# An encoder block on eight cores: stage-1 jobs in a new order, weights by column parts, and several waits and places moved with them

### Which function is being tuned?

```python
a = rmsnorm(h, g_mix);  z = a @ w_in                  # 1024 -> q 512 | k 128 | v 128 | zu 512 | zv 512
attn = windowed_gqa(q, k, v, sink)                    # 128-token blocks, keys of blocks n-1, n, n+1, ALiBi bias
vv = layernorm(gelu(zv), ln_g, ln_b)
sgu = gelu(zu) * (einsum('hts,bnshc->bnthc', w_s, vv) + b_s)      # mixing inside 128-token chunks
h = h + concat(rmsnorm(attn), rmsnorm(sgu)) @ w_out   # 1024 -> 1024
gate, val = split(rmsnorm(h, g_ffn) @ w_up)           # 2 x 2816
h = h + (gelu(dwconv3(gate)) * val) @ w_down          # 2816 -> 1024
h = h + (p @ w_ple_proj) * sigmoid(rmsnorm(h, g_ple) @ w_ple_gate)
return rmsnorm(h, g_final)
```

### What was edited?

The list of stage 1 is written out: a list for the first two pairs (`FIRST`), one for every later pair (`STEADY`), in which the elementwise jobs, loads and stores stand explicitly too, and one for the last block (`LAST`), with the gate and value jobs 0 to 6 of window 0 among it. The input weights come as four tensors (key and value, query, and two halves for the gated unit) in the order of their use. The bias product has 128 rows, zero but for 16, in place of 16. All blocks are turned by DMA; the turned rows and the gelu's output lie where the key, value and query weights were, and the first five rows of the down weights move elsewhere. A down matmul waits for its own column of `uT` instead of for all 22. Banks are chosen by a model of when each comes free, and MIX, RB and T take one bank instead of two.

```diff
+STEADY = [("KV", 0), ("SC", -1, 0), ("SC", -1, 1), ("SC", -1, 2), ("LN_B", -1), ("NORM_ATT", -2), ("MASK", -1, 0), ("MIX", -2), ("RB", 0),
+          ("Q", 0, 0), ("MASK", -1, 1), ("MASK", -1, 2), ("NORM_SGU", -2), ("Q", 0, 1), ("OUT", -3), ("STATS", 1), ("T", -2), ("STORE_H", -3),
+          ("PV", -1), ("LOAD_X", 5), ("OUT", -2), ("NORM_ATT", -1), ("MIX", -1), ("STORE_H", -2), ("SC", 0, 0), ("SC", 0, 1), ("SC", 0, 2),
+          ("MASK", 0, 0), ("NORM_SGU", -1), ("LOAD_X", 6), ("UVZ", 0), ("MASK", 0, 1), ("MASK", 0, 2), ("UVZ", 1), ("LN_A", 0), ("LN_B", 0),
+          ("PV", 0), ("T", -1), ("LN_A", 1)]
+FIRST = [("KV", 0), ("RB", 0), ("Q", 0, 0), ("Q", 0, 1), ("DIAG", 1), ("KV", 1), ("SC", 0, 1), ("SC", 0, 2), ("RB", 1), ("Q", 1, 0), ("MASK", 0, 1),
...
+LAST = [("SC", 31, 0), ("SC", 31, 1), ("NORM_ATT", 30), ("LN_B", 31), ("MASK", 31, 0), ("U", 0, 0), ("MIX", 30), ("MASK", 31, 1), ("NORM_SGU", 30),
+        ("U", 0, 1), ("U_END", 0, 0), ("OUT", 29), ("LOAD_A", 4), ("T", 30), ("STORE_H", 29), ("PV", 31), ("MIX", 31), ("NORM_ATT", 31), ("NORM_SGU", 31),
+        ("U", 0, 2), ("U_END", 0, 1), ("OUT", 30), ("LOAD_UP", 5, 0), ("LOAD_UP", 5, 1), ("LOAD_A", 5), ("U", 0, 3), ("U_END", 0, 2), ("STORE_H", 30),
+        ("U", 0, 4), ("U_END", 0, 3), ("T", 31), ("U", 0, 5), ("U_END", 0, 4), ("OUT", 31), ("U", 0, 6), ("U_END", 0, 5), ("STORE_H", 31),
+        ("LOAD_GFIN",), ("LOAD_DN", 2)]
...
+            if i == NPAIR - 1 and j == ("OUT", -3):
+                put("TURN", 0)
+                put("TURN", 1)
...
 def banks_of(jobs):
-    at, pair = {}, 0
+    at, free, pe, act, dve = {}, [0.0] * 8, 0.0, 0.0, 0.0
...
+        elif name in ("MIX", "RB", "T"):
+            b = min(range(8), key=lambda k: (max(free[k], pe), -free[k ^ 1]))
+        else:
+            b = min(range(0, 8, 2), key=lambda k: max(free[k], free[k + 1]))
...
-    dn = at("dn", 0, [NFC, D], BF16)
+
+    cT_r = [at("cT", 4608 * j, [8, PW + 32], BF16) for j in range(2)]
+    ge_r = [after("ge", [PW], BF16) for _ in range(2)]
+    dn_b = after("dn", [NFC - DNA, D], BF16)
...
-                    pe.matmul(ps(b), bs2x[0:16, :], ind16[0:16, :], start=False, stop=True, skip_group_check=True).then_inc(mix_made)
+                    pe.matmul(ps(b), bs2x, ind16, start=False, stop=True, skip_group_check=True).then_inc(mix_made)
...
-                    q.wait_ge(u_done, NFC * (w + 1))
                     for ci in range(NFC):
-                        q.wait_ge(dn_in[0 if ci < 6 else 1 if ci < 14 else 2], 16)
-                        mm = pe.matmul(ps(b), uT[:, ci, ts], dn[:, ci, half * 512:half * 512 + 512], start=ci == 0, stop=ci == NFC - 1)
+                        q.wait_ge(u_done, NFC * w + ci + 1)
+                        q.wait_ge(dn_in[0 if ci < DNA else 1 if ci < 14 else 2], 16)
+                        mm = pe.matmul(ps(b), uT[:, ci, ts], dn_row(ci)[:, half * 512:half * 512 + 512], start=ci == 0, stop=ci == NFC - 1)
...
                 if name == "SETUP":
+                    for h in range(2):
+                        pool.dma_start(wkv[:, 4 * h:4 * h + 4, :], rows(wkv_d, 4 * h, 4 * h + 4, 256)).then_inc(wkv_in[h], 16)
+                    load_xT(0)
+                    for h in range(2):
+                        pool.dma_start(wq[:, 4 * h:4 * h + 4, :], rows(wq_d, 4 * h, 4 * h + 4, 512)).then_inc(wq_in[h], 16)
...
+                    sp.dma_start(gvec, gvec_d).then_inc(gvec_in, 16)
                     load_x(0)
                     load_x(1)
-                    sp.dma_start(gvec, gvec_d).then_inc(gvec_in, 16)
...
+                    q.wait_ge(wq_in[1], 16)
                     load_x(2)
                     load_x(3)
...
+                    q.wait_ge(wz_in[1], 16)
+                    for n in range(4, 8):
+                        load_x(n)
...
-                elif name == "TURN" and job[1] >= PE_TURNED:
+                elif name == "TURN":
```

More of the change, by code:

```diff
@@ new lines @@
+FIRST = [("KV", 0), ("RB", 0), ("Q", 0, 0), ("Q", 0, 1), ("DIAG", 1), ("KV", 1), ("SC", 0, 1), ("SC", 0, 2), ("RB", 1), ("Q", 1, 0), ("MASK", 0, 1),
+         ("MASK", 0, 2), ("Q", 1, 1), ("STATS", 2), ("PV", 0), ("SC", 1, 0), ("SC", 1, 1), ("SC", 1, 2), ("NORM_ATT", 0), ("MASK", 1, 0),
+         ("MASK", 1, 1), ("MASK", 1, 2), ("SCALE_WZ", 0), ("SCALE_WZ", 1), ("UVZ", 0), ("PV", 1), ("SC", 2, 0), ("SC", 2, 1), ("SC", 2, 2),
+         ("NORM_ATT", 1), ("MASK", 2, 0), ("MASK", 2, 1), ("MASK", 2, 2), ("LN_A", 0), ("UVZ", 1), ("LN_B", 0), ("PV", 2), ("LN_A", 1), ("SETUP_BIAS",),
+         ("LOAD_XT", 2), ("UVZ", 2), ("LN_B", 1), ("MIX", 0), ("NORM_SGU", 0), ("LN_A", 2), ("UVZ", 3), ("MIX", 1), ("NORM_SGU", 1), ("SCALE_WOUT",),
+         ("LN_A", 3), ("LN_B", 2), ("T", 0), ("OUT", 0), ("T", 1), ("STORE_H", 0), ("LOAD_X", 8), ("LOAD_XT", 3)]
@@ L48, in group_of @@
+U_BEFORE = 7
 def group_of(ci):
@@ L66, in put @@
         name, n = job[0], job[1] if len(job) > 1 else None
[L67 to L80, removed]
+        if name == "P3":
             later(1, "SQ_OUT", n)
@@ L96, in order @@
     put("SETUP")
+    for j in FIRST:
+        put(*j)
     fill = [(gi, part) for gi in range(5) for part in range(2)]
     scales = [(gi, part, k) for gi in range(5) for part in range(2) for k in range(8)]
[L99 to L139, removed]
-                put("SCALE_UP", *scales.pop(0))
@@ new lines, in order @@
+    for i in range(2, NPAIR):
+        if fill:
+            put("LOAD_UP", *fill.pop(0))
+        ready = 80 - 8 * len(fill) - 8
+        for m, j in enumerate(STEADY):
+            at = j[1] + (i if j[0] in ("KV", "RB", "Q", "STATS") else 2 * i)
+            if j[0] in ("SC", "MASK") and j[2] not in keys_of(at):
+                continue
+            if (j[0] == "LOAD_X" and at >= NBLK) or (j[0] == "STATS" and at >= NPAIR):
+                continue
+            put(j[0], at, *j[2:])
+            if m % 5 == 4 and scales and 80 - len(scales) < ready:
+                put("SCALE_UP", *scales.pop(0))
+            if i == NPAIR - 2 and j == ("OUT", -3):
+                put("LOAD_A", 0)
+            if i == NPAIR - 2 and j == ("UVZ", 0):
+                put("LOAD_A", 1)
+            if i == NPAIR - 2 and j == ("UVZ", 1):
+                put("NORM_A", 0)
+            if i == NPAIR - 1 and j == ("NORM_SGU", -2):
+                put("NORM_A", 1)
+                put("LOAD_A", 2)
+                put("LOAD_A", 3)
+            if i == NPAIR - 1 and j == ("OUT", -3):
+                put("TURN", 0)
+                put("TURN", 1)
+            if i == NPAIR - 1 and j == ("OUT", -2):
+                put("NORM_A", 2)
+            if i == NPAIR - 1 and j == ("UVZ", 0):
+                put("NORM_A", 3)
+                put("TURN", 2)
+                put("TURN", 3)
+            if i == NPAIR - 1 and j == ("UVZ", 1):
+                put("LOAD_DN", 0)
+                put("LOAD_DN", 1)
@@ L141, in order @@
         if i + 2 < NPAIR:
             put("LOAD_XT", i + 2)
[L143 to L162, removed]
     while scales:
         put("SCALE_UP", *scales.pop(0))
-    later(3, "LOAD_DN", 2)
+    for j in LAST:
+        put(*j)
     for w in range(NW):
-        for ci in range(2 if w == 0 else 0, NFC):
-            if ci == 4:
+        for ci in range(U_BEFORE if w == 0 else 0, NFC):
+            if ci == (10 if w == 0 else 4):
                 put("LOAD_R", 2 * w)
@@ L213, in order @@
     return jobs
+TAKES = {"KV": 1.75, "RB": 0.22, "Q": 1.75, "SC": 0.25, "PV": 0.75, "UVZ": 3.45, "MIX": 0.45, "T": 0.45, "OUT": 3.45, "U": 1.77, "DN": 4.75,
+         "G": 1.73, "P3": 0.86}
+READS_ACT = {"SC": 1.11, "UVZ": 1.11, "U": 1.0, "G": 1.2}
+READS_DVE = {"KV": 0.7, "RB": 0.42, "Q": 1.22, "PV": 1.2, "MIX": 0.69, "T": 0.68, "OUT": 1.22, "U": 1.5, "DN": 1.22, "P3": 2.2}
+ELSE_ACT = {"NORM_ATT": 0.8, "NORM_SGU": 0.8, "STATS": 2.5}
+ELSE_DVE = {"MASK": 0.76, "LN_A": 1.7, "LN_B": 0.8}
 def banks_of(jobs):
-    at, pair = {}, 0
+    at, free, pe, act, dve = {}, [0.0] * 8, 0.0, 0.0, 0.0
     for j in jobs:
         name = j[0]
[L221 to L229, removed]
+        act += ELSE_ACT.get(name, 0)
+        dve += ELSE_DVE.get(name, 0)
+        if name not in TAKES:
+            continue
+        if name in ("Q", "DN", "G") and j[-1] == 1 and (name, j[1], 0) in at:
+            b = at[name, j[1], 0]
+        elif name in ("MIX", "RB", "T"):
+            b = min(range(8), key=lambda k: (max(free[k], pe), -free[k ^ 1]))
+        else:
+            b = min(range(0, 8, 2), key=lambda k: max(free[k], free[k + 1]))
+        at[j] = b
+        mine = [b] if name in ("MIX", "RB", "T") else [b, b + 1]
+        pe = max([pe] + [free[k] for k in mine if (name, j[1], 0) not in at or j[-1] == 0]) + TAKES[name]
+        done = pe
+        if name in READS_ACT:
+            act = done = max(act, pe) + READS_ACT[name]
+        if name in READS_DVE and not (name in ("Q", "DN") and j[-1] == 0):
+            dve = done = max(dve, done) + READS_DVE[name]
+        for k in mine:
+            free[k] = done
     return at
@@ L254, in build_nc @@
```

(119 more changed lines are left out.)

21 lines of the change are left out of this document (2 added, 19 removed).

### What does the profiler show before the change?

How to read it: one execution, slowest core, us unless ns; L and a number is a source line. 1 busy time by engine, 2 the same in 40 slices (tenths; PEclk the granted TensorE clock), 3 DMA queues, 4 the chain that set the end, 5 groups by cost and what they waited for, 6 DMA issues and landing times.

```text
span 1617.2 us, 33077 instructions; the slowest of 8 cores (1609.9 to 1617.2 us)
## 1 busy us (share of the span) xinstructions
PE 1505.8 (93%) x11136; PEld 993.0 (61%) x11136; DVE 906.1 (56%) x1745; ACT 716.4 (44%) x1308; POOL 421.3 (26%) x800
## 2 busy tenths in 40 slices
PE   4589999999989999999999999999999999999996
PEld 2246556566557758576675857667585766758573
DVE  1467766676656547365463736546373654637364
ACT  2356675666654325243352524334252443425242
POOL 3146776776531101111010111101011110100001
PEclk9799999999999999999999999999999999999998
DMA  9746576653399212223032122403222130312122
GB/s 178 136 92 137 138 170 138 145 138 86 103 199 173 74 45 64 64 52 102 14 95 59 51 64 52 101 15 95 59 51 65 50 102 15 95 33 50 25 52 66
DMA packets 94806, 139.30 MB, mean 86 GB/s; under 512 B 66448, under 2 KB 68656, under 8 KB 92592
## 3 DMA queue, kind: packets, MB, share of 16 engines
q1 hardware_dynamic: 86400, 100.69, 21.2%
q0 software_dynamic: 8240, 36.49, 14.9%
HBM read 124.62 MB, written 33.55 MB: 98 GB/s over the span
## 4 chain that ended last, share of the span: by engine, by line
PE 79%; DVE 7%; issue 5%; DMA 4%; ACT 3%; POOL 1%; DVEq 0%; ACTq 0%; POOLq 0%; SPq 0%
PE ps L621 20%; PE ps L608 15%; PE ps L612 15%; PE ps L583 7%; PE ps L630 6%; PE ps L550 6%; PE ps L510 3%; DMA winb<-w_in_b 3%; DVE t L903 2%; PE ps L525 1%; DMA bs2x<-mT 1%; DVE hR L932 1%; DVE sg L929 1%; PE ps L539 1%; DVE uT L917 1%
## 5 line engine op out<-in xcount | busy, mean ns | idle before, releaser
L608 PE MATMUL ps<-cT,upg 128*128 128x258 bf16 x2816 | 373.3, 273 | 0.0
L612 PE MATMUL ps<-cT,upv 128*128 128x256 bf16 x2816 | 364.0, 272 | 3.6 <-DVE uT L917 3.6
L621 PE MATMUL ps<-dn,uT 128*128 128x512 bf16 x1408 | 325.9, 393 | 37.2 <-DVE uT L917 37.2
L608 PEld LDWEIGHTS ps<-cT,upg 128*128 128x128 bf16 x2816 | 274.3, 97 | 43.2
L612 PEld LDWEIGHTS ps<-cT,upv 128*128 128x128 bf16 x2816 | 272.6, 97 | 42.3 <-issue 7.1
L728 ACT ACTIVATE t<-ps,convp 128x256 f32<-128x256 f32 x352 | 196.1, 561 | 196.1 <-PE ps L608 188.0
L951 POOL TENSOR_SCALAR ss<-ss 128x1 f32<-128x1 f32 (+1 forms) x112 | 21.5, 192 | 993.6 <-ACT sg L754 448.3
L621 PEld LDWEIGHTS ps<-dn,uT 128*128 128x128 bf16 x1408 | 140.8, 101 | 216.0 <-issue 63.6
L903 DVE SCALAR_TENSOR_TENSOR t<-ps,convp,t 128x256 f32<-128x256 f32 x352 | 169.6, 482 | 101.1 <-ACT t L728 100.6
L905 DVE SCALAR_TENSOR_TENSOR t<-ps,convp,t 128x256 f32<-128x256 f32 x352 | 170.3, 484 | 38.0 <-DVE t L903 1.4
L750 ACT ACTIVATE sg<-ps 128x1024 f32<-128x1024 f32 x32 | 32.8, 1024 | 333.1 <-PE ps L630 332.9
(11 more groups left out here) (112 smaller groups left out, 1521.9 us busy)
## 6 DMA issues: line engine op xcount, KB each, us to landing
x<-x SPq DMA_DIRECT2D x32, 512.0 KB, 4.7
hmid<-x SPq DMA_DIRECT2D x32, 512.0 KB, 8.6
hA<-hmid SPq DMA_DIRECT2D x32, 512.0 KB, 4.5
hR<-hmid SPq DMA_DIRECT2D x32, 512.0 KB, 4.7
out<-hR SPq DMA_DIRECT2D x32, 512.0 KB, 3.0
xT<-xT POOLq DMA_DIRECT2D x16, 512.0 KB, 8.6
upg<-w_up POOLq DMA_DIRECT2D x4, 1024.0 KB, 15.3
upv<-w_up POOLq DMA_DIRECT2D x4, 1024.0 KB, 15.7
```

Of the source, the lines that this page charges most:

```text
L608: mm = pe.matmul(ps(b)[:, 0:PW + 2], up[gi, 0][:, k, o:o + 128], cT[:, k, LH - 1:LH + PW + 1], start=k == 0, stop=k == 7)
L612: mm = pe.matmul(ps(b + 1)[:, 0:PW], up[gi, 1][:, k, o:o + 128], cT[:, k, LH:LH + PW], start=k == 0, stop=k == 7)
L621: mm = pe.matmul(ps(b), uT[:, ci, ts], dn[:, ci, half * 512:half * 512 + 512], start=ci == 0, stop=ci == NFC - 1)
```

### What were the times without the change?

| | us |
|---|---|
| time, median of 3 runs | 1618.42 (1618.37 to 1620.94) |
| the profiled execution's own time | 1618.72 |
| its span, slowest core | 1617.2 |
| TensorE (PE) busy | 1505.8 (93%) |
| VectorE (DVE) busy | 906.1 (56%) |
| ScalarE (ACT) busy | 716.4 (44%) |
| GpSimd (POOL) busy | 421.3 (26%) |

### What did the forecast say?

TensorE was taken to bound the kernel; 35 (down waits) + 8 (clock) + 15 (start) + 8 (passage) + 4 (bias product, scores) = 70 us won, so 1548 us, 8 in 10 between 1536 and 1570.

### Did it help?

Run time went up by 3.1%.

The changed kernel is slower: its time is 1.0311 of the time before, 95% interval 1.0281 to 1.0341. Some runs of either kernel were disturbed by a low clock on a whole die; the times and ratios here leave those out, and the changed kernel then takes 1669.25 and 1670.0 us, where 1548 was forecast. The profiled execution took 1669.25 us.

A forecast was written before the change was run, and what follows sets the result against it.

The forecast's parts named there:

- a new order there cannot fill idle time: Stage 1's steady stretch, 110 to 400 us: TensorE is busy 289.50 of 290 us at clock 1.00, so reordering gains nothing there.
- the bias product and the scores: Stage 1's blocks: a shorter bias product, with scores standing together, saves about 4 us over 32 blocks.
- the strongest way to a slower end: New order and modelled banks stall TensorE in most of 16 windows and 14 pairs, some 5 us each: about 1700 us; slower 0.02.
- The start: Kernel start: key and value weights alone start the first product sooner, more products cover the later bias; 15 of 39 us won.
- The down projection's gaps: Stage 2, ahead of the down matmuls: waiting only for their own column removes 35 of 37.2 us of waits.
- the clock: Stage 2, granted clock 0.99 from 560 to 1590 us: if the gaps cause that, about 8 us come back.
- The passage: 400 to 490 us, 7.9 us idle at clock 0.94: seven gate jobs and five turnings off TensorE give perhaps 8 us.
- the turnings taken off TensorE: Passage to stage 2: five turnings leave TensorE, part of the perhaps 8 us won there with seven gate jobs.
- The bias product: Stage 1's bias product may fall from 0.32 to 0.22 us, part of the about 4 us over 32 blocks.

### Why was the prediction wrong?

The forecast was 1548 us, 70 us faster; measured were 1669 us, 51 us slower. Of the 121 us between them 64 lie in the steady pairs of stage 1, 38 at its start and 30 at the passage to stage 2; stage 2 itself gained 12 more than forecast. **The main cause is the new order of the steady pairs**: twelve pairs with the same matmuls took 358.35 us instead of 300.02, with TensorE idle 45.2 us instead of 0.5. With the order of before put back, and everything else left changed, the same pairs took 303.60 us and the kernel 1603.3 us, 66 us less.

**The step that failed** is "a new order there cannot fill idle time", read as if the order could then do no harm beyond a remote chance. TensorE was busy 289.5 of 290 us there: it could not gain, but it could lose, because VectorE, ScalarE and GpSimd worked 186 to 204 us of those 290, and only the order kept their work ahead of TensorE's need. The new order stands three scores in a row, whose banks ScalarE empties at 1.1 us a score, puts the end of a layer norm, which waits for GpSimd, ahead of the attention output on VectorE, and leaves one short product between a transpose and the projection that reads it. The sum counted 4 us as won there, for the bias product and the scores; 60 were lost. The prediction did name this as the strongest way to a slower end, at some 5 us a pair; 4.9 was measured, but no working was given for the size, and the same 5 us that it put on each window of stage 2 did not come. It gave a slower end a chance of 2 in 100 and did not set the new list against the durations of the page, which might have shown the scores meeting full banks. That it blamed the modelled banks as well was wrong: with banks in turn the kernel took 1672.6 us, as slow. Which of the three weighs most was not taken apart.

**The start**: 15 us were counted as won, 22.6 were lost. That the key and value weights come sooner is right (TensorE's waits for the first key product fell from 21.4 to 16.2 us), but the next product then waited 8.3 us for the rows' scale, 0.6 before, and the first query product began at 28.2 us instead of 26.9. What was overlooked is that engines walk one list: ScalarE came to the third pair's statistics at 47.0 us, and those rows are asked for only when the last input weight is in, so it stood 18.6 us, VectorE's masks behind it, and the scaling of weights that had landed at 41.7 us behind the masks. With that one job later the kernel took about 1653 us, 16 less. The second pair's rows, asked for later as well, held the copy of the keys on ScalarE in the same way, and the first scores waited 8.2 us for it.

**The down projection's gaps**: right in kind, too small in size. 35 us of idle time go, as forecast; for the clock 8 us were counted and 20 came, since the same matmuls took 1028.9 us instead of 1048.5. The line that lets a down matmul wait for its own column, alone, in the kernel before, gave 1564 us, 55 less, where 43 were counted. It was the whole change's only gain of size.

**The passage**: 8 us were counted as won, 22.3 were lost. Seven gate jobs did go among the last block. But the turnings taken off TensorE, counted as a gain, put a DMA in the path: the first gated product has to wait until blocks 2 and 3 are turned, the fourth block's DMA took 26.8 us, beside 3.6 MB of down weights, and TensorE stood 10.1 us for a bank behind it. TensorE idled 29.4 us there instead of 10.3; two more waits, of 4.5 and 5.3 us, are for banks of the attention output. Before, the first down weights were asked for 16 us behind the 16th pair's key product (439.4 against 423.4 us), after, 39 us behind (545.4 against 506.3), since in their new places all of them wait at least for the last input projection; in the old place the first part waited only for the last query product. With these weights loaded still later the 10.1 us went, but the down matmuls waited 11.1 us for weights, and the kernel took 1672 to 1678 us. That the new places are at fault is argued from these issue times; neither undoing the places nor turning the first blocks on TensorE again was tried.

**The bias product** took 0.22 us with 128 rows instead of 0.32, from its start to that of the product behind it, as forecast.

### What carries over to other kernels?

Where one engine is busy all the time and the others two thirds of it, a new order can only lose: walk the new list once, engine by engine, with the measured durations, and look for the job that asks for a bank or an operand less than its reader's time after it was made. Where all engines walk one list in order, a job whose data comes late holds everything behind it on its engine, also what has nothing to do with it. Take a change of many parts apart: here one line was worth 55 us, and the rest cost 105.

### What did the runs show of the hardware?

Ahead of the down matmuls TensorE waited 2.3 to 2.4 us in each of the sixteen windows of the kernel before. Behind ten of these gaps the granted clock was 0.66 over the next 5 us, between the levels of 1.2 and 2.4 GHz; behind the other six it stayed at 1.00. One of the ten, with the stretch that holds the gap and the two behind it:

```profile
716.70:719.08 2.38, 0.06 (x1) 0.03 (x1) 1.81 (x5) 1.36 (x3) 0.00 (x0) 1.00 0.49 93
719.08:721.50 2.42, 2.42 (x8) 0.94 (x9) 0.19 (x1) 0.30 (x2) 1.64 (x3) 0.64 0.11 24
721.50:724.00 2.50, 2.50 (x9) 0.91 (x8) 0.00 (x0) 0.00 (x0) 0.21 (x1) 0.67 0.00 0
```

The 44 down matmuls behind that gap, and those behind one of the six, of the same length:

```profile
719.08 11.34 PE L621 MATMUL ps<-dn,uT 128*128 128x512 bf16 x44 [2.32 <-DVE uT L917]
```

```profile
580.22 9.66 PE L621 MATMUL ps<-dn,uT 128*128 128x512 bf16 x44 [2.32 <-DVE uT L917]
```

So a gap cost 1.7 us more behind it, or nothing; what sets the ten apart from the six is not shown. Over stage 2 the clock cost 20 us beside 35 us of idle time, and 17 of the 20 lie in the down matmuls (325.9 us busy before, 308.9 after). In the kernel with the column wait alone, which has no such gap, the clock of stage 2 is 1.00. The Trainium skill (TensorE: Matmul & The Clock Gate, Part 1) says that the array falls back to half its clock when the engine has lately been idle; the trace agrees behind ten of the gaps, with 0.64 behind one of 2.32 us, and not behind the other six. In the steady pairs after, where single gaps were at most 1.4 us but several came close together, the clock was 0.96 and came back to 1.00 with the old order.
